# Moving the FFN norm rows to SyncE's queue and summing the squares of q and k in rows: a two-layer decoder trunk on one core

## The edit

Four parts. (1) The gain and shift rows of the two FFN norms are loaded by SyncE's queue, behind the last expert's weights, on a semaphore of their own; VectorE waits for norm rows of any layer norm only after the statistics of the first tile, ahead of the centring. (2) The squares of q and k are summed with the squares as the moving operand, 256 columns, four heads in four column groups of TensorE, into 32-row strips of one bank, so eight heads in two rounds; ScalarE takes the logarithm of k's rows, and four transposes in all (two for k, in the middle of a projection, two for q) turn the sums back to tokens. (3) The mask matmul of the decay exponents leaves out the middle 128 columns, where it added zeros. (4) ScalarE takes one head pair's exponentials ahead of the tanh in steps 6 to 9 and loads the table of ln and exp once ahead of k's logarithm.

```diff
@@ sync, load_experts
                         load_unit(layer, 3 * e + m)
+                sp.wait_ge(s.w1_used, s.e + LN_FREE)
+                for i, src in enumerate((a["ffn_ln_g"][layer], a["ffn_ln_b"][layer])):
+                    sp.dma_start(lnp[1 + 2 * layer][:, i], src.partition_broadcast(P)).then_inc(ffn_ln_in, 16)
@@ gpsimd
+            nc.gpsimd.memset(head_one[:, 0:1], 0.0)
+            nc.gpsimd.memset(head_one[:, 1:2], 1.0)
+            nc.gpsimd.memset(head_one[:, 2:], 0.0)
...
             pool.wait_ge(fast[0].h_ps, NE)
-            load_ln(1, a["ffn_ln_g"][0], a["ffn_ln_b"][0])
             pool.dma_start(cw_in, a["gdn_conv_w"][0].rearrange("w (c p) -> (w c) p", p=P)).then_inc(gdn_in, 16)
...
-            pool.wait_ge(fast[1].h_ps, 2 * NE)
-            load_ln(3, a["ffn_ln_g"][1], a["ffn_ln_b"][1])
@@ tensor, gdn
                     for j in range(DJ):
+                        if (n, i, j) == (6, 0, DJ // 2):
+                            turn_norms(0)
                         last = mm(psum[n % 2][:, i * SEQ:(i + 1) * SEQ],
...
-                def squares(m):
-
-                    pe.wait_ge(sq_sb, m + 1)
-                    w, at = m // 4, 2 * (m % 4)
-                    for i in range(2):
-                        for t in range(NT):
-                            u = t * GH + at + i
-                            last = mm(psum[2 + w][:, u:u + 1], sq[:, m % 2, i, t * P:(t + 1) * P], k("ones")[:, 0:1],
-                                      start=True, stop=True)
+                def squares(w, r_):
+
+                    pe.wait_ge(sq_sb, 4 * w + 2 * r_ + 2)
+                    for q in range(4):
+                        last = mm(psum[2 + w][q * 32:(q + 1) * 32, 0:SEQ], head_one[:, 1 - r_:33 - r_], sq[:, q // 2, q % 2],
+                                  start=(r_ == 0), stop=(r_ == 1), tile_position=(0, q * 32))
                     last.then_inc(ss_ps, 1)
+
+                def turn_norms(w):
+
+                    pe.wait_ge(nr_sb, w + 1)
+                    for t in range(NT):
+                        last = transpose(psum[2 + w][:, SEQ + t * P:SEQ + (t + 1) * P], norm_rows[w][:, t * P:(t + 1) * P], ident)
+                    last.then_inc(nr_ps, 1)
...
-                        last = mm(bank, mask_bf[:], ident_bf[:].rearrange("p x c -> p (x c)"), start=False, stop=True)
+                        last = mm(bank.rearrange("p (x c) -> p x c", x=3)[:, 0:3:2], mask_bf[:], ident_bf[:],
+                                  start=False, stop=True)
...
-                    if 2 <= n < 10:
-                        squares(n - 2)
+                    if n == 0:
+                        pe.wait_ge(init, 2)
+                    if n in (3, 5, 7, 9):
+                        squares((n - 3) // 4, (n - 3) // 2 % 2)
+                    if n == 10:
+                        turn_norms(1)
@@ scalar, gdn
+                def by_token(w):
+
+                    turned = psum[2 + w][:, SEQ:].rearrange("p (t q s) -> p t q s", t=NT, q=4)
+                    return turned[:, :, :, 0:2].rearrange("p t q r -> p t r q")
+
                 for n in range(17):
+                    if n == 6:
+                        nc.scalar.preload_act_table_set("natural_log_exp_and_others")
+                        act.wait_ge(ss_ps, 2)
+                        do(norm_rows[0], psum[2][:, 0:SEQ], ACT.Ln, bias=eps[:, 0:1]).then_inc(nr_sb, 1)
+                        act.wait_ge(nr_ps, 1)
+                        for t in range(NT):
+                            copy(ln_k[:, t].rearrange("p (r q) -> p r q", r=2), by_token(0)[:, t]).then_inc(lnk_sb, 1)
+                        for t in range(NT):
+                            do(norm_k[:, t].rearrange("p (r q) -> p r q", r=2), by_token(0)[:, t], ACT.Exp,
+                               scale=0.5).then_inc(nk_sb, 1)
+                        act.wait_ge(col_sb, 1)
+                    if 6 <= n < 10:
+                        decays(2 * (n - 6))
                     if n >= 1:
                         act.wait_ge(cv_sb, 2 * n)
...
-                    if n == 6:
+                    if 6 <= n < 10:
+                        decays(2 * (n - 6) + 1)
+                    if n == 10:
                         act.wait_ge(ss_ps, 4)
-                        do(ln_k.rearrange("p t h -> p (t h)"), psum[2][:, 0:NT * GH], ACT.Ln, bias=eps[:, 0:1]).then_inc(lnk_sb, 1)
-                        act.wait_ge(lnk_sb, 1)
-                        own.link(do(norm_k, ln_k, ACT.Exp, scale=0.5))
-                        act.wait_ge(col_sb, 1)
-                    if 6 <= n < 10:
-                        for e in range(2):
-                            decays(2 * (n - 6) + e)
+                        copy(norm_rows[1], psum[3][:, 0:SEQ]).then_inc(nr_sb, 1)
@@ vector
-                dve.wait_ge(ln_in, 32 * (n + 1))
...
+                    if t == 0:
+                        dve.wait_ge(ffn_ln_in if n % 2 else ln_in, 32 * (n // 2 + 1))
                     gained(t)
...
                 for n in range(16):
+                    if n == 6:
+                        dve.wait_ge(lnk_sb, 2)
+                        dve.wait_ge(gc_sb, 1)
...
                     if n >= 1:
                         silu(n - 1)
...
-                    if n == 10:
-                        dve.wait_ge(ss_ps, 8)
-                        v.tensor_scalar(out=eps_q.rearrange("p t h -> p (t h)"), in0=psum[3][:, 0:NT * GH], scalar1=GDN_EPS,
-                                        scalar2=GDN_EPS * 4 * GD * GD / 4, op0=ALU.add, op1=ALU.mult).then_inc(epq_sb, 1)
+                    if n == 11:
+                        dve.wait_ge(nr_ps, 2)
+                        for t in range(NT):
+                            turned = psum[3][:, SEQ + t * P:SEQ + (t + 1) * P].rearrange("p (q s) -> p q s", q=4)
+                            v.tensor_scalar(out=eps_q[:, t].rearrange("p (r q) -> p r q", r=2),
+                                            in0=turned[:, :, 0:2].rearrange("p q r -> p r q"), scalar1=GDN_EPS,
+                                            scalar2=GDN_EPS * 4 * GD * GD / 4, op0=ALU.add, op1=ALU.mult).then_inc(epq_sb, 1)
```

More of the change, by code:

```diff
@@ L234, in build @@
         mask_bf = sb("mask_bf", [P, P], BF16)
-        ident_bf = sb("ident_bf", [P, 3, P], BF16)
+        ident_bf = sb("ident_bf", [P, 2, P], BF16)
+        head_one = sb("head_one", [P, 1 + 32])
         head_bf = sb("head_bf", [P, VH], BF16)
@@ L332, in build @@
         sq = area(64, [2, 2, SEQ])
+        norm_rows = (area(68, [SEQ]), area(64, [SEQ]))
         vT = area(68, [2, 2, SEQ])
@@ L395, in build @@
                              "col_sb", "epq_sb"))
+        ffn_ln_in = sem("ffn_ln_in")
+        nr_sb, nr_ps, nk_sb = sem("nr_sb"), sem("nr_ps"), sem("nk_sb")
         cv_ps, xc_sb, cv_sb, ce_sb, si_sb, sq_sb, ss_ps, vt_ps, r_sb = (
@@ L1020, in v_tokens @@
                     else:
-                        pe.wait_ge((lnk_sb, epq_sb)[hk], 1)
+                        pe.wait_ge((nk_sb, epq_sb)[hk], 2)
                     for t in range(NT):
@@ L1322, in evacuate_v @@
                     act.wait_ge(vt_ps, hk + 1)
+                    act.wait_ge(nk_sb, 2)
                     for t in range(NT):
@@ L1362, in gdn @@
                         if m >= 2:
-                            act.wait_ge(ss_ps, m - 1)
+                            act.wait_ge(ss_ps, m // 2)
                         do(sq[:, m % 2], gq[:, m // 4, 2 * (m % 4):2 * (m % 4) + 2], ACT.Square).then_inc(sq_sb, 1)
@@ L1567, in attention @@
                         own(v.tensor_copy(mask_bf[:], k("mask_a")[:, 0:P]))
-                        own(v.tensor_copy(ident_bf[:, 0], ident))
-                        own(v.memset(ident_bf[:, 1], 0.0))
-                        own(v.tensor_copy(ident_bf[:, 2], ident))
+                        for x_ in range(2):
+                            own(v.tensor_copy(ident_bf[:, x_], ident))
                         own(v.tensor_copy(head_bf[:], k("stack")[:, 0:VH]))
@@ L1828, in gdn @@
                 for n in range(16):
+                    if n == 6:
+                        dve.wait_ge(lnk_sb, 2)
+                        dve.wait_ge(gc_sb, 1)
+                        by_head = col_bias.rearrange("p t (k e) -> p t k e", e=2)
+                        v.tensor_tensor(out=by_head, in0=by_head, in1=ln_k.unsqueeze(3).to_broadcast([P, NT, GH, 2]),
+                                        op=ALU.subtract).then_inc(col_sb, 1)
                     if n >= 1:
```

## What the kernel has to compute

```python
def layer_norm(x, g, b):
    mu = xf.mean(-1); var = square(xf - mu).mean(-1)
    return (xf - mu) * rsqrt(var + LN_EPS) * g + b

def gdn_mixer(x, w_in, conv_w, a_log, dt_bias, norm_g, w_out):
    qkv, z, b, a = split(x @ w_in)
    qkv = silu(causal_dwconv(qkv, conv_w))          # 4096 channels, 4 taps
    q, k = l2norm(q), l2norm(k)                     # t * rsqrt(sum(t*t) + eps), 8 heads, repeated to 16
    beta, g = sigmoid(b), -exp(a_log) * softplus(a + dt_bias)
    # per chunk: decay[i,j] = exp(gc_i - gc_j) for i >= j;  l_mat = (beta k) k^T * decay;  triangular solve;
    # then o = o * rsqrt(mean(o*o) + eps) * norm_g * silu(z), and  o @ w_out

x = layer_norm(ALPHA * x + mix, mix_ln_g[layer], mix_ln_b[layer])
ffn = moe_ffn(x, ...)
x = layer_norm(ALPHA * x + ffn, ffn_ln_g[layer], ffn_ln_b[layer])
```

## Where the time went without the edit

| | before |
|---|---|
| median of 3 runs | 1385.89 us |
| profiled execution: time / span in the profile | 1384.39 us / 1382.6 us |
| mean granted TensorE clock | 0.951 |
| PE busy | 1138.6 us (82%) |
| DVE busy | 402.1 us (29%) |
| ACT busy | 230.7 us (17%) |
| DMA, mean over the span | 334 GB/s |
| 620 to 760 us (GDN projections): PE / DVE / ACT busy of 140 us | 134.4 / 77.3 / 53.8 us |

### Profiler output for the unedited kernel

How to read it: one execution, slowest core, us unless ns; L and a number is a source line. 1 busy time by engine, 2 the same in 40 slices (tenths; PEclk the granted TensorE clock), 3 DMA queues, 4 the chain that set the end, 5 groups by cost and what they waited for, 6 DMA issues and landing times. The chain is left out here.

```text
span 1382.6 us, 34094 instructions
## 1 busy us (share of the span) xinstructions
PE 1138.6 (82%) x14931; PEld 722.0 (52%) x14931; DVE 402.1 (29%) x1109; ACT 230.7 (17%) x612; POOL 14.4 (1%) x29
## 2 busy tenths in 40 slices
PE   8898789967777768849899999988987667777784
PEld 4444455544444445538788458444654444444553
DVE  1244522211111111234458844133221111111113
ACT  0133211100100001113442214111110001001011
POOL 0000000000000000020000000000000000000000
PEclk9999999999999999979999999999999999999997
DMA  9933599999999999992233333589999999999995
GB/s 358 368 122 152 231 382 426 428 425 427 427 425 428 426 425 426 425 384 91 96 122 122 122 123 122 207 346 388 425 424 428 425 426 429 424 426 427 425 424 239
DMA packets 63150, 461.36 MB, mean 334 GB/s; under 512 B 3824, under 2 KB 4000, under 8 KB 30320
## 3 DMA queue, kind: packets, MB, share of 16 engines
q1 hardware_dynamic: 61680, 455.92, 80.4%
q0 software_dynamic: 1408, 4.56, 0.9%
HBM read 459.41 MB, written 1.05 MB: 333 GB/s over the span
## 5 line engine op out<-in xcount | busy, mean ns | idle before, releaser
L866 PE MATMUL bank<-ring,arena 128*32 128x128 f32 x4544 | 167.0, 305 | 111.1 <-DMA ring<-in_moe_w 97.3
L866 PEld LDWEIGHTS bank<-ring,arena 128*32 128x32 f32 x4544 | 145.3, 120 | 128.3 <-DMA ring<-in_moe_w 98.9
L866 PE MATMUL bank<-arena 128*32 128x128 f32 x3520 | 115.9, 285 | 64.2 <-DMA arena<-in_moe_w 49.9
L866 PEld LDWEIGHTS bank<-arena 128*32 128x32 f32 x3520 | 102.0, 112 | 76.3 <-DMA arena<-in_moe_w 56.9
L1198 ACT ACTIVATE arena<-bank 128x256 f32<-128x256 f32 (+3 forms) x178 | 75.1, 423 | 354.5 <-PE bank L837 136.9
L824 PE MATMUL bank<-x,pick 128*32 128x256 f32 x1024 | 130.0, 637 | 0.4 <-DVEq L1645 0.4
L1700 DVE SCALAR_TENSOR_TENSOR gated<-gated,bank 128x128 f32<-128x128 f32 x64 | 18.4, 288 | 376.7 <-ACT gated L1277 376.7
L968 PE MATMUL bank<-xy,ring 128*128 128x256 f32 x512 | 114.7, 382 | 0.0
L968 PEld LDWEIGHTS bank<-xy,ring 128*128 128x128 f32 x512 | 96.5, 191 | 12.9 <-issue 0.4
L880 PE MATMUL bank<-ring,hT 128*32 128x256 f32 x1632 | 98.6, 382 | 0.4 <-ACT hT L1198 0.4
L1277 ACT ACTIVATE gated<-bank 128x128 f32<-128x128 f32 x64 | 17.7, 277 | 439.0 <-PE bank L866 439.0
(11 more groups left out here) (246 smaller groups left out, 975.6 us busy)
## 6 DMA issues: line engine op xcount, KB each, us to landing
ring<-in_moe_w SPq DMA_DIRECT2D x122, 2048.0 KB, 40.0
arena<-in_moe_w SPq DMA_DIRECT2D x66, 2048.0 KB, 40.5
ring<-in_gdn_w_in SPq DMA_DIRECT2D x12, 2048.0 KB, 9.4
ring<-in_ab_w_in SPq DMA_DIRECT2D x5, 2048.0 KB, 20.9
ring<-in_gdn_w_out SPq DMA_DIRECT2D x4, 2048.0 KB, 8.3
held<-in_moe_w SPq DMA_DIRECT2D x2, 2048.0 KB, 19.6
ring<-in_ab_w_out SPq DMA_DIRECT2D x2, 2048.0 KB, 24.6
xy<-in_moe_w SPq DMA_DIRECT2D x2, 2048.0 KB, 13.9
```

The lines of the kernel that those rows point to most:

```text
L866: last = mm(psum[5][h * CAP:(h + 1) * CAP, m * FH:(m + 1) * FH], xeT[:, j], slot_tile(slots[m])[:, j, h // 2 * SEQ + h % 2:(h // 2 + 1) * ...
```

## On the chip

The edit saved 1.0% of the run time.

In the first set of runs the changed kernel took 1372.13 us (median; 1368.71 to 1375.08) against 1386.82 us before, ratio 0.9896 with a 95% interval of 0.9880 to 0.9913. In a second set it took 1374.99 us against 1385.92 us, ratio 0.9921 (0.9902 to 0.9939). The gain is 11 to 15 us.

The account below looks back on a forecast made before the run. Bounds: at the FFN norms the chain of last expert, VectorE's norm and next stage; in the GDN's projections TensorE. Gains 4.0 + 0.6 + 3.7 + 0.5 + 3.0 = 11.8 us, 1 us held back: 1375 us, range 1371 to 1381.

Parts of the forecast that it names:

- the waits for ScalarE's exponentials: GDN projections: TensorE's waits total 5.2 us, 3.8 of them at the first pair; 3 us off.
- 2 us of waiting for the new turn: GDN projections: of the 5.2 us of waits for exponentials, 2 us left, with a turn through TensorE in that chain.
- 3.7 us off: GDN projections: squares' bundles of 6.5 us replaced by 2.2 us of matmuls and 0.6 us of transposes.
- the norms: Two FFN norms: statistics start earlier, 4.0 us at the first and 0.6 us at the second, no wait for rows.
- strongest way to a slower kernel: Norm rows land late, step 6's turn stalls TensorE and ScalarE, some 8 us each; about 1390 us; slower: chance 0.03.
- the narrow mask: Decay exponents' mask matmuls in the GDN: narrower ones give perhaps 0.5 us.
- what was held back: GDN: 1 us taken off the gain for VectorE's inversion, busy for most of the later steps.

## Looking back

### Why the time came out inside the range, and which steps of the forecast were off

The forecast was 1375 us (1371 to 1381), from gains of 4.0 and 0.6 us at the two FFN norms, 3.7 us from the squares, 0.5 us from the mask matmul and 3.0 us from waits, less 1 us held back. The kernel took 1372.13 us in one set of runs and 1374.99 us in the next, ratios 0.9896 and 0.9921. The total was right, in part by luck: two terms were wrong, in opposite directions.

- **Main cause, mis-sized: the waits for ScalarE's exponentials.** The forecast gave this term 3.0 us. With only the order changed in which ScalarE works (k's logarithm and one pair's exponentials ahead of the tanh, one table load in place of two ahead of them, and VectorE's subtraction for them ahead of its SiLU), the kernel took 1378.42 us against 1385.48, ratio 0.9953 (0.9936 to 0.9970): 7.1 us, of 11 to 15 us for the whole change. The trace adds up to the same, 7.3 us. With the wait of 3.76 us gone, the projection half and wait in step 6 took 3.76 us from start to start in place of 7.38, 3.6 us less. Three waits of 0.50 us went, each of them 0.65 us from start to start. And 1.7 us went that the forecast left out: behind the long wait TensorE's granted clock had fallen (mean 0.76), and the matmuls up to the next step took 7.26 us where they took 5.58 us without the wait. The forecast also kept 2 us of waiting for the new turn through TensorE (the transposes that bring the sums back to tokens); in the changed kernel 0.28 us was left.
- **Failed: "3.7 us off" by the squares.** The forecast took it that what a TensorE busy for 134 of 140 us is spared reaches the end. The matmuls became cheaper as said: bundles of 0.56 us four times and turns of 0.21 to 0.27 us, in place of 0.81 us eight times; with the old squares put back, the projections were 3.1 us longer. But that did not reach the end. The kernel with all but the new squares took 1372.38 us, beside 1374.99 us for the changed kernel in the same set of runs. With the new squares the stretch from the z blocks to the third round of the inverse took 61.3 us, with the old ones 55.8 us, since the z blocks (8 matmuls of 512 columns each) behind two waits of 1.8 and 1.1 us then ran partly at the low clock (8.70 and 9.86 us in place of 7.03 and 7.13). All four profiles with the new squares have 59.7 to 61.3 us there, all four without them 55.8 to 57.5 us. Not all of the 5.5 us is theirs: in the kernel before, with the norm part alone and with ScalarE's order alone the second of these z blocks took 8.83 us, and only norms, order and narrow mask together brought it to 7.13.
- **Why the low clock goes with the new squares is open.** It is shown as an association in eight profiles; no run separates the squares' own load on TensorE from the shifted times at which the later waits fall. In the same four profiles, and in none of the others, TensorE also paused for 0.18 to 0.80 us in the 32x32 matmuls ahead of the second z block, waiting for nothing that the profile shows, with longer matmuls behind the pause; whether that pause is a cause of the low clock or goes with its onset is open too. The Trainium skill ("TensorE: Matmul & The Clock Gate", What's actually happening) says that how busy TensorE has been recently decides between 1.2 and 2.4 GHz, and that the monitor does not start anew with a kernel. The traces agree in so far as the wait's length alone does not decide: the same wait of 1.82 us left the z block at 7.03 us in five profiles and stretched it to 8.4 to 8.7 us in three, each time in the same place. What does decide, no run here tests.
- **Right: the norms.** The forecast was 4.0 + 0.6 us for loading the gain and shift rows of the two FFN norms by SyncE's queue. With that part alone the kernel took 1382.14 us against 1385.48, ratio 0.9980 (0.9967 to 0.9993), or 3.3 us. In its trace the span from the last copy to the statistics fell from 5.71 and 2.30 us to 1.95 us at each norm, 4.1 us in all. The rows, queued behind the last expert's weights, kept nobody waiting: in the changed kernel they were issued 31 us earlier than before (566.5 in place of 597.7 us at the first norm) and landed 2.3 us before the statistics began. The forecast's strongest way to a slower kernel was that they land late at both norms and that the new turn stalls TensorE and ScalarE on each other, some 8 us each; neither came.
- **Right in size: the narrow mask.** The matmuls of the decay exponents (two per head of a pair) took 0.65 us up to the product before and 0.56 us after, eight times: 0.7 us, against 0.5.
- **Wrong reason for what was held back.** The forecast took off 1 us for VectorE's inversion of the triangular blocks. TensorE's two waits for VectorE there, 1.82 us and 1.15 or 1.14 us, were the same before and after. What took back 3.6 us in the profiled execution was the clock (mean 0.92 in that stretch, 0.97 before), with the pause of 0.30 us.

Up to the first z block the parts add: the order alone gave 6.4 us in the projections of its profile, or 7.3 without 0.9 us of low clock at their start, the mask 0.7 and the squares 3.1 us, 11.1 us in all, as measured. Under the old order the squares and the mask gave 3.0 us in place of 3.8, because TensorE's waits for ScalarE grew from 5.2 to 8.0 us.

### What to carry to other kernels

Before making an engine's own work cheaper, look at what the engine waits for and at what comes behind the wait: here moving one table load, one tanh and one wait for another engine off the chain to the exponentials, all at once, was worth 7 us, while a cheaper form of the squares that saved 3 us locally showed no gain in the end. Count with a wait of TensorE also the matmuls at the low clock that follow it. And when a local gain is sure in the trace, compare the stretches behind it, too, and run the kernel without that part: only the run without the new squares showed that no gain of theirs reached the end. For small rows that are needed late, look at when they are issued: here, issued 31 us earlier behind large loads, they were there in time.

### What the hardware showed that was not expected

- Waits of 1.8 and 1.1 us, with TensorE otherwise busy nearly all the time, were followed by the low clock in some kernels and not in others, and in the same places in each of the three profiles that have the full GDN change (TensorE was busy 57.75 of 61.01 us there in the first of them; 8.44, 8.37 and 8.70 us for one z block; 9.88, 9.88 and 9.86 us for the other; 7.03 and 7.13 us at the full clock). A longer wait did not always bring it: one of 3.01 us, with the new squares under the old order, was followed by the full clock (mean 1.00 over the next step). And where TensorE waits for VectorE ahead of the projections, the low clock lasted into the first of them behind a wait of 4.43 us (8.10 us for 16 matmuls) and was over by then behind waits of 5.88, 5.80 and 6.08 us (7.17 us).
- Four matmuls of 256 columns in float32 in four column groups took 0.56 us together, where a matmul of 256 columns over the whole array takes 0.45 us (16 of them in 7.15 us): the four ran side by side.
- The gain and shift rows, issued on SyncE's queue just behind three blocks of 2 MB, landed 32 to 36 us after their issue and still before the statistics at both norms. The same rows on GpSimd's queue landed 9.6 us after theirs at the first norm (shift rows), but issued 31 us later they held it up by 5.3 us in the kernel before and 5.4 us with the norm part left out. No run issues them early on GpSimd's queue, so what the queue by itself does is not shown.
